# Both modulation vectors of the next layer moved behind the last router logits

## The diff under test

TensorE computes v = 0 behind the logits of all three tiles, where v = 1 was, and v = 1 behind the running sums ("place"), directly before the transposes of both. The claim of the PSUM bank moves along. The queue of SyncE waits, in layer 0, until all ring slots are given back before it loads the second expert into buffer 1, which covers slots that v = 1 reads. The work itself is the same.

```diff
--- before.py
+++ after.py
@@ -439,6 +439,9 @@
                 with sp.Else():
                     sp.wait_ge(xg_in[0], second // 2 * 16)
                     stop_here(sp, "sp")
+                with sp.If(L < DEPTH - 1):
+                    sp.wait_ge(ring_free, (before_last(L) + 1) * ITEMS)
+                    stop_here(sp, "sp")
                 load_up(follows, 1)
                 load_down(follows, 1)
                 sp.wait_ge(table_ready, L + 1)
@@ -866,9 +869,6 @@
                 attend(L, N_STEPS - 1)
                 for t in range(TILES):
                     out_proj(L, t)
-                with pe.If(L < DEPTH - 1):
-                    claim(pe, L, "index")
-                    first_mods(lambda j: item(L, NEXT0 + j), 0)
                 router_T(L, 0)
                 pe.wait_ge(constb_ready, 5)
                 router(L, 0)
@@ -877,7 +877,8 @@
                 router_T(L, 2)
                 router(L, 2)
                 with pe.If(L < DEPTH - 1):
-                    first_mods(lambda j: item(L, NEXT0 + j), 1)
+                    claim(pe, L, "index")
+                    first_mods(lambda j: item(L, NEXT0 + j), 0)
 
                 pe.wait_ge(mask_ready, L + 1)
                 claim(pe, L, "place")
@@ -891,6 +892,7 @@
                                     start=(t == 0), stop=(t == TILES - 1), skip_group_check=True)
                 produced(ins, "place")
                 with pe.If(L < DEPTH - 1):
+                    first_mods(lambda j: item(L, NEXT0 + j), 1)
                     first_mods_T(L + 1)
 
                 pe.wait_ge(from_ready, L + 1)
```

## What the kernel has to compute

```python
def _layer(x, cond, ...):
    shift1, scale1, gate1, shift2, scale2, gate2 = _modulation(cond, w_mod, b_mod)   # six vectors per layer
    h = _layer_norm(x) * (1 + scale1) + shift1
    ...
    x = _post_norm(x, gate1 * y, ln1_g, ln1_b)
    h = _layer_norm(x) * (1 + scale2) + shift2
    x = _post_norm(x, gate2 * _moe(h, w_router, b_router, w1, w3, w2), ln2_g, ln2_b)

def _moe(h, w_router, b_router, w1, w3, w2):
    scores = sigmoid(h @ w_router)                 # 16 experts in 4 groups
    # best group, then its top-2 experts; gates are their normalised scores
    hid = silu(h @ w1) * (h @ w3) * gates
    return sum over experts of hid @ w2
```

## The kernel as it stood

| what | value |
|---|---|
| time, median of 3 runs (lowest to highest) | 930.55 us (928.45 to 931.26) |
| the profiled execution: its own time / its span | 932.3 us / 930.6 us |
| TensorE matmul, busy share of the span | 82% |
| VectorE, ScalarE, GpSimd | 34%, 23%, 11% |
| mean granted clock of TensorE | 0.914 |
| VectorE ends the last `h2` of layer 0 (L1408, tile 2) | at 280.17 us |
| granted clock in 281.20 to 284.20 us (third router, layer 0) | 1.00 |
| granted clock in 292.00 to 295.80 us (layer 0) | 0.50 |

### Profiler output for the unedited kernel

The page is one execution under the profiler, slowest core; times in us unless marked ns, Lnnn a source line. Parts: engine busy times, 40 slices in busy tenths (PEclk is TensorE's granted clock), DMA queues, the critical chain, the costliest instruction groups (busy, mean ns, idle before and its releaser), DMA issues.

```text
span 930.6 us, 13549 instructions
## 1 busy us (share of the span) xinstructions
PE 758.6 (82%) x4106; PEld 488.4 (52%) x4107; DVE 317.8 (34%) x745; ACT 216.4 (23%) x508; POOL 106.6 (11%) x160
## 2 busy tenths in 40 slices
PE   4899999878986799999239999987799279999800
PEld 1685555545875554545138655554488165455400
DVE  0202202653497310101182230245628750001137
ACT  0320111654001122323124011145500102122210
POOL 0410100001000110103243000000000111001030
PEclk8799999999997899999759999989999678999965
DMA  8983396497066799898483423329421379973241
GB/s 373 404 283 131 130 398 256 187 388 301 31 227 246 307 419 424 318 423 334 132 358 137 168 90 117 127 71 389 192 91 46 129 304 420 424 306 136 90 158 68
DMA packets 37747, 221.83 MB, mean 238 GB/s; under 512 B 4688, under 2 KB 5280, under 8 KB 20784
## 3 DMA queue, kind: packets, MB, share of 16 engines
q1 hardware_dynamic: 19152, 157.39, 42.4%
q0 software_dynamic: 12064, 49.37, 14.4%
q10 hardware_dynamic: 6464, 14.23, 4.3%
HBM read 193.65 MB, written 27.33 MB: 237 GB/s over the span
## 4 chain that ended last, share of the span: by engine, by line
PE 67%; DVE 13%; issue 7%; DMA 6%; ACT 2%; POOL 2%; ACTq 1%; SPq 1%; DVEq 0%; POOLq 0%
PE psum L552 20%; PE psum L706 8%; PE psum L549 7%; PE psum L639 6%; PE psum L715 6%; PE psum L732 4%; DMA big<-in_experts 3%; PE psum L503 3%; PE psum L743 3%; PE psum L487 3%; PE psum L684 2%; DMA big<-in_weights 2%; PE psum L697 1%; POOL shared L1814 1%; PE psum L571 1%
## 5 line engine op out<-in xcount | busy, mean ns | idle before, releaser
L552 PE MATMUL psum<-big 128*128 128x384 f32 x576 | 186.8, 486 | 0.0
L552 PEld LDWEIGHTS psum<-big 128*128 128x128 f32 x576 | 109.1, 190 | 74.8
L1642 DVE SCALAR_TENSOR_TENSOR shared<-shared,psum 128x256 f32<-128x256 f32 x28 | 11.8, 422 | 232.4 <-ACT shared L1137 232.4
L639 PE MATMUL psum<-big 128*128 128x256 f32 x384 | 83.4, 379 | 1.6 <-ACT big L1066 1.6
L639 PEld LDWEIGHTS psum<-big 128*128 128x128 f32 x384 | 72.8, 190 | 11.8 <-issue 2.0
L715 PE MATMUL psum<-big,shared 128*64 128x256 f32 x576 | 72.2, 407 | 3.4 <-ACT shared L1126 2.2
L706 PE MATMUL psum<-big,shared 128*128 128x512 f32 x160 | 72.0, 604 | 0.4
L549 PE MATMUL psum<-big 128*128 128x256 f32 x288 | 67.4, 397 | 1.2 <-ACT big L949 1.2
L549 PEld LDWEIGHTS psum<-big 128*128 128x128 f32 x288 | 57.2, 200 | 10.2 <-ACT big L949 2.0
L715 PEld LDWEIGHTS psum<-big,shared 128*64 128x64 f32 x576 | 44.5, 147 | 26.6 <-issue 9.1
L487 PE MATMUL psum<-const,big 128*128 128x128 f32 x104 | 20.5, 322 | 41.0 <-ACT big L942 28.7
(11 more groups left out here) (253 smaller groups left out, 893.8 us busy)
## 6 DMA issues: line engine op xcount, KB each, us to landing
big<-in_weights SPq DMA_DIRECT2D x80, 1024.0 KB, 7.6
big<-in_experts SPq DMA_DIRECT2D x22, 2048.0 KB, 16.4
big<-in_experts SPq DMA_DIRECT2D x22, 1024.0 KB, 13.5
moe_rows<-ln_b POOLq DMA_DIRECT2D x3, 3584.0 KB, 26.3
moe_rows<-shared ACTq DMA_DIRECT2D x10, 512.0 KB, 5.3
moe_rows<-shared ACTq DMA_DIRECT2D x36, 128.0 KB, 7.4
ln_b<-in_ln POOLq DMA_DIRECT2D x4, 1024.0 KB, 8.0
gate_b<-mod_rows POOLq DMA_DIRECT2D x4, 1024.0 KB, 7.8
```

The source lines that it names most:

```text
L552: ins = pe.matmul(bank(name)[:, 0:T], w[piece][:, k, part * P:(part + 1) * P], hT[:, k, :], start=(k == 0), stop=(k == KC - 1))
L639: ins = pe.matmul(out, mix[:, k, t * P:(t + 1) * P], w[:, k, :], start=(k == 0), stop=(k == KC - 1), skip_group_check=True)
```

## Expected

It took layer 0 as bound by a chain: third tile's router on TensorE, routing sums on VectorE, lead expert's rows. 930.55 + 0.3 (later logits) + 1.2 gave some 932.1 us, range 929.9 to 935.8.

## On the chip

The changed kernel took 933.64 us (926.09 to 938.64), the kernel before 929.89 us (927.57 to 933.61), each the median of 22 executions. The profiled execution took 934.21 us, its span is 932.5 us, and its mean granted clock 0.915.

A forecast was written before the change was run, and what follows sets the result against it.

The forecast's parts named there:

- within 0.3%: Whole kernel: time stays within 0.3% of the kernel before, chance 0.66; faster had 0.06, slower 0.28.
- The third router comes sooner but slower: Layer 0, third tile's router: starts 0.96 us earlier, takes 4.39 us against about 3.13; logits about 0.3 us later.
- The first vector lies in the shadow of the routing sums: Layer 0, behind the logits: the first vector, 3.66 us at full clock, hides where the second lay.
- The second vector with its copy, transposes and register loads outgrows the shadow, and the lead rows start 1.5 us later: Layer 0, behind the running sums: vector ends near 294.6, transposes near 296.5, lead expert's rows start about 297.4.
- Whatever moves the start of the lead rows moves the end, and by as much: Layer 0's lead expert rows onward: TensorE works without a gap, so nothing later absorbs the 1.5 us delay.
- The slow rival: Layer 0, second vector: the low clock lasts into it, it takes 7.3 us, total about 936 us; no separate chance given.

## Afterwards

### Why the prediction was nearly right, and what it left out

The prediction said 932.1 us from 930.55, that is 1.5 us or 0.16% slower, in a range of 929.9 to 935.8 us. The direction and the range held. The size did not: measured were 933.64 against 929.89 us, a ratio of 1.0035, and the likeliest case "within 0.3%" was narrowly missed. A second comparison of the same two kernels gave 935.42 against 930.44 us, a ratio of 1.0064 (1.0040 to 1.0087), so the loss is some 3 to 6 us and the forecast 1.5 us of it.

**The main cause** is the place of the second modulation vector behind the running sums. Two kernels that differ by this place alone, both with the first vector in the idle gap ahead of the third router, took 930.12 us (second vector ahead of the sums) and 937.24 us (behind them). With the second vector alone moved, the kernel took 933.89 us against 929.56. So the loss doesn't need the move of the first vector. Nor does it come from the added wait of SyncE's queue for the ring slots: it is in the kernel of 930.12 us too, and in the changed kernel the queue issued the second expert's first load at 308.68 us, long after the second vector had ended (293.81 us) and given the last slot back.

Point by point:

- *The third router comes sooner but slower.* Right. The prediction took it from layer 1 of the kernel before, where the same router ran behind the same kind of gap. With the first vector gone from ahead of the routers, TensorE idled 4.09 us, the granted clock was 0.50, and the eight transposes took 1.97 us instead of 1.12. The router started 0.96 us sooner, as forecast (the two times that the forecast named for it are 1.03 us apart, which it did not explain), and the logits ended 14.91 us behind the output projection, against 14.62: 0.3 us later, as forecast. With the first vector put into the gap the transposes took 1.16 us. The Trainium skill (TensorE: Matmul & The Clock Gate, section "HAM oscillation — how this bites in real kernels") says that a wait for data can let the clock fall, so that the next burst of matmuls starts at the low one. The trace agrees: 0.50 behind 4.09 us of idle time.
- *The first vector lies in the shadow of the routing sums.* Nearly. The term was taken at 3.66 us, its length at full clock; begun at 0.50 it took 6.31 us in one profile and 5.48 in another. In the first it outlasted VectorE's work on the mask, and the sums started 21.09 us behind the output projection, 0.6 us later than before (20.48); in the second 0.44 us of idle time were left behind it, and they started at 20.76 us.
- *The second vector with its copy, transposes and register loads outgrows the shadow, and the lead rows start 1.5 us later.* Right in size: 27.71 and 27.43 us in two profiles against 26.18. From the start of the sums to the lead rows were 6.62 us on TensorE (0.31 for the sums, 3.66 for the vector, 0.72 for the copy, 0.66 for the transposes, 1.27 for register loads); VectorE's part over the same stretch took 5.70 (290.19 to 295.89 us in the kernel before). The 0.92 us between them and the 0.61 us by which the sums came later are the 1.53 us. The transposes were forecast at 1.11 us and took 0.66, and the register loads at 0.9 and took 1.27, so two errors nearly cancel: that the sum came out is in part luck. With one load moved ahead of the sums the 1.27 and 1.32 us of two profiles became 0.27 and 0.36, what ended the wait was VectorE again, and the time was 1.0023 (1.0005 to 1.0040) of before.
- *Whatever moves the start of the lead rows moves the end, and by as much.* This is the step that failed. The forecast took the expert loop behind them as fixed. It was 2.0 and 2.5 us longer in the two profiles of the changed kernel (154.2 and 154.7 us from the lead rows to the last down projection, against 152.3), and the last down projection of the layer started 3.5 and 3.7 us later than before the change. The trace shows what the loop lost: single expert projections that ran partly at half clock, the lead expert's up at 5.26 us for 3.67 in one profile, a later one at 8.80 for 7.10 in the other. Over all profiles such a dip makes an up projection 1.4 to 1.7 us longer. The pause behind the first of the two dips was 0.34 us shorter for it (2.56 for 2.90); the rest of the loss lies in the second expert's up (6.13 and 6.14 us for 5.92) and in most of the other pauses, which hold register work and were up to 0.3 us longer. The last down projections of the two kernels, before and changed:

```profile
448.15 1.94 PE L743 MATMUL psum<-big,shared 128*64 128x512 f32 x8 [2.14 <-ACT shared L1150]
...
450.69 1.94 PE L746 MATMUL psum<-big,shared 128*64 128x512 f32 x8 [2.14 <-ACT shared L1152]
```

- *The slow rival*, the low clock lasting into the second vector, did not come in the changed kernel: with the first vector close ahead of it, it took 3.66 us. It came in part where nothing stood ahead of it: 5.55 us with only the second vector moved, 4.87 with the first one in the gap ahead of the third router.

How the place of the second vector brings the dips isn't shown. In layer 0 they go with it: all six profiles with the second vector behind the sums have at least one among the up projections (5.26; 8.80; 5.15; 5.36; 8.80 and 5.36; 5.10 and 8.80 us), the two with it ahead have none at those places, and the last down projection starts 3.5 to 4.3 us later in the six and 0.3 us earlier in the other kernel with it ahead. But the dips are not of the change's making alone. In layer 1, where the work is as it was before the change, the lead expert's up took 5.20 us in the profile of the kernel before, 5.22 to 5.28 in four others and 3.67 in three:

```profile
757.94 5.20 PE L715 MATMUL psum<-big,shared 128*64 128x256 f32 x32 [1.11 <-ACT shared L1126]
```

And from the last down projection of layer 0 to the end of the program the eight profiles took 478.0 to 484.0 us (482.5 in the kernel before, 481.8 and 483.7 in the changed one), with no order by kernel. So one profile can account for a stage but not for a total: only the medians carry the loss, and of the 7.1 us between the two kernels above some 3 stay unaccounted for (3.9 are reached at the last down projection of layer 0).

The executions point the same way as the six profiles: the mean granted clock was 0.9133 over 27 executions of the changed kernel and 0.9169 over 35 of the kernel before. At equal clock the comparison settles nothing: with a clock of 0.913 to 0.915 the changed kernel took 933.3 us (10 of them) and the one before 931.6 (9); between 0.916 and 0.918 the two are even, with only 4 of the changed kernel; below 0.913 they are 5.4 us apart, with only 2 of the kernel before.

One register load early left the idle time ahead of the lead rows at 0.3 us, and I had hoped that it would keep the clock up; its two profiles have two such dips each. The late dip (8.80 us) does have a sign in the traces: it stands in the three profiles in which TensorE paused 1.55 to 1.59 us for register work just ahead of it, and in none of the five with a pause of 1.32 to 1.36 at the same place. The clock was still 1.00 in these longer pauses and fell behind them. But at another place a pause of 1.63 us had no dip behind it, and why the pauses differ stays open, as does what sets the number and place of the dips. The Trainium skill (TensorE: Matmul & The Clock Gate, section "A second HAM failure mode: psum-queue depth-cycling") tells of a kernel in which the clock swings because TensorE pauses briefly between groups of matmuls. The trace agrees as far as it goes: the late dip follows such a pause of 1.59 us, and the kernel before, with 1.36 us there, has none.

### What to carry to other kernels

Work that hides in another engine's shadow has a length of its own: add its copy, its transposes and the register loads queued behind it, and compare that with the shadow (here 6.6 us against 5.7). Taking work out of a place where it seemed to be in the way can open a gap that lowers TensorE's clock for the next critical step; look for the same step elsewhere in the trace behind such a gap, as layer 1 showed it here. And where a later loop pauses and starts again, a shift of a microsecond can come with dips of the clock that cost as much again, as it did here without a cause being shown, so leave the range open to the slow side.

### What the runs showed of the hardware

- One register load with its wait, moved ahead of the running sums in TensorE's queue, took 1.0 us off the idle time behind the transposes (1.27 and 1.32 us to 0.27 and 0.36). What was left was a wait for VectorE, so the load can cost more than that.
- The lead rows (L700, 24 matmuls of 128x128 by 128x128 in float32) hardly depend on the granted clock: 5.94 us with the clock at 1.00 throughout, 6.00 us at a mean of 0.54 in the kernel with the second vector ahead of the sums, 6.09 us in layer 1 of the kernel before, started at 0.50. The modulation vector (L518, 64 matmuls) does: 3.66 us at 1.00, 6.31 us begun at 0.50.
- The time of the changed kernel spread wider than that of the kernel before, 926.09 to 938.64 us against 927.57 to 933.61, and its longest executions have the lower mean clocks (938.27 us at 0.908, 926.09 us at 0.922).
